# Layer 1's scan: projection weight tiles run whole in six of a group's ten steps

## What was changed

The halves of a weight tile, which were spread over all ten steps of a group, are put together: both halves of tile m run behind one step. Steps 2, 4, 7 and 9 have none. The first half of the next group's tile 0, which ran behind step 9 of the group before (and at the end of the head), now runs behind step 0 with the second half.

```diff
-        half_at = {0: ((1, 0, 1), (1, 1, 0)), 1: ((1, 1, 1),), 2: ((1, 2, 0),), 3: ((1, 2, 1),), 4: ((1, 3, 0),),
-                   5: ((1, 3, 1), (1, 4, 0)), 6: ((1, 4, 1),), 7: ((1, 5, 0),), 8: ((1, 5, 1),), 9: ((2, 0, 0),)}
+        unit_at = {0: 0, 1: 1, 3: 2, 5: 3, 6: 4, 8: 5}
...
                     half(g, m, 1)
                     if m >= 4:
                         turn(g, m - 4)
-                half(nxt(g), 0, 0)
...
-                    for by, m, hh in half_at[n]:
-                        if more >= by:
-                            half(nxt(g, by), m, hh)
+                    if more and n in unit_at:
+                        for hh in range(2):
+                            half(nxt(g), unit_at[n], hh)
```

## The program it belongs to

```
def odd_mixer(h, s0, w_in, conv_w, conv_b, dt_bias, a_log, d_skip, norm_w, w_out):
    z, xbc, dt_raw = split_last(h @ w_in, ODD_COLS)          # the projection
    xbc = jax.nn.silu(centred_dwconv(xbc, conv_w, conv_b))   # 3 taps
    xs, bm, cm = split_last(xbc, (C_INNER, C_BC, C_BC))
    y = xs * d_skip[:, None]
    for d in range(N_DIR):
        ...
        yd, sd = ssd_chunkwise(xs, dt, a, bm, cm, s0[:, d])  # reversed in time for d == 1
        y = y + yd
    y = rms_norm(y * silu(z), norm_w)
    return y @ w_out, jnp.stack(st, 1)
```

## Where the time went without the edit

| what | value |
|---|---|
| time, median of 3 runs | 2574.51 us (2572.98 to 2578.35) |
| profiled execution: its time, its span | 2581.07 us, 2579.3 us |
| busy over the span: PE, DVE, ACT | 2339.9, 1327.4, 885.6 us |
| chain that ended last, by engine | PE 77%, DVE 16%, DMA 3% |
| chain, the projection's matmuls (L2459) | 11% of the span |
| granted TensorE clock, whole span | 0.949 |
| L2459's matmuls, first and last start | 1410.7 and 1891.2 us |

### One profiled run, no edit

The page is one execution under the profiler, slowest core; times in us unless marked ns, Lnnn a source line. Parts: engine busy times, 40 slices in busy tenths (PEclk is TensorE's granted clock), DMA queues, the critical chain, the costliest instruction groups (busy, mean ns, idle before and its releaser), DMA issues.

```text
span 2579.3 us, 49764 instructions
## 1 busy us (share of the span) xinstructions
PE 2339.9 (91%) x21286; PEld 2187.7 (85%) x21286; DVE 1327.4 (51%) x2499; ACT 885.6 (34%) x1796; POOL 0.2 (0%) x4
## 2 busy tenths in 40 slices
PE   5999877799978999999985999999987999999998
PEld 4999763588868899999983988888867989999997
DVE  5543274566564533334224588888886353333422
ACT  3322323233332422223123566666654142221312
POOL 0000000000000000000000000000000000000000
PEclk8999786799999999999996999999998999999999
DMA  6222364200001222222225333333352222222222
GB/s 235 75 74 74 115 213 136 55 7 3 3 7 44 64 74 74 74 74 68 68 92 173 88 105 101 105 101 101 99 197 89 74 66 74 74 74 74 65 71 78
DMA packets 320945, 221.97 MB, mean 86 GB/s; under 512 B 11644, under 2 KB 305114, under 8 KB 320474
## 3 DMA queue, kind: packets, MB, share of 16 engines
q1 hardware_dynamic: 261744, 182.97, 23.3%
q10 hardware_dynamic: 58986, 35.85, 4.7%
HBM read 210.46 MB, written 8.34 MB: 85 GB/s over the span
## 4 chain that ended last, share of the span: by engine, by line
PE 77%; DVE 16%; DMA 3%; ACT 2%; issue 2%; ACTq 0%; DVEq 0%; SPq 0%
PE bank L280 50%; PE bank L2459 11%; PE bank L1432 2%; DMA ring<-in_mod_w_dram 1%; DVE arena L1672 1%; PE bank L1531 1%; PE bank L335 1%; DVE ring_low L2552 1%; PE bank L2494 1%; PE bank L1549 1%; PE bank L2498 1%; DVE arena L1674 1%; DVE arena L634 1%; DVE arena L635 1%; DVE w_split L289 1%
## 5 line engine op out<-in xcount | busy, mean ns | idle before, releaser
L289 DVE TENSOR_TENSOR w_split<-ring,w_split 128x1024 fp32r<-128x1024 f32 (+1 forms) x192 | 230.6, 1202 | 654.5 <-ACT w_split L286 654.3
L280 PE MATMUL bank<-shifted_high,w_split 128*128 128x320 f32 (+1 forms) x2816 | 538.0, 313 | 10.5 <-DVE shifted_low L2085 10.5
L280 PEld LDWEIGHTS bank<-shifted_high,w_split 128*128 128x128 f32 x2816 | 448.1, 190 | 11.0 <-issue 11.0
L286 ACT ACTIVATE w_split<-ring 128x1024 fp32r<-128x1024 f32 (+1 forms) x192 | 199.6, 1041 | 700.6 <-PE bank L280 344.4
L280 PE MATMUL bank<-wide_high,w_split 128*128 128x320 f32 x1920 | 370.9, 313 | 30.2 <-DVE wide_low L1931 13.8
L280 PEld LDWEIGHTS bank<-wide_high,w_split 128*128 128x128 f32 x1920 | 307.9, 191 | 34.5 <-issue 24.5
L280 PE MATMUL bank<-shifted_low,w_split 128*128 128x320 f32 (+1 forms) x1408 | 323.0, 310 | 0.0
L280 PE MATMUL bank<-narrow_high,w_split 128*128 128x320 f32 x1280 | 245.3, 313 | 14.4 <-DVE narrow_low L762 7.1
L280 PEld LDWEIGHTS bank<-shifted_low,w_split 128*128 128x128 f32 x1408 | 240.8, 191 | 0.0
L280 PE MATMUL bank<-wide_low,w_split 128*128 128x320 f32 x960 | 221.6, 312 | 0.0
L280 PEld LDWEIGHTS bank<-narrow_high,w_split 128*128 128x128 f32 x1280 | 203.5, 190 | 17.1 <-issue 10.0
(11 more groups left out here) (437 smaller groups left out, 3095.2 us busy)
## 6 DMA issues: line engine op xcount, KB each, us to landing
ring<-in_ffn_w_in_dram SPq DMA_DIRECT2D x88, 512.0 KB, 3.8
ring<-in_mod_w_dram SPq DMA_DIRECT2D x80, 512.0 KB, 4.7
ring<-in_od_w_in_dram SPq DMA_DIRECT2D x48, 512.0 KB, 4.0
arena<-cumulative_decays ACTq DMA_DIRECT2D x80, 256.0 KB, 3.5
ring<-in_ev_w_in_dram SPq DMA_DIRECT2D x32, 512.0 KB, 3.8
ring<-in_ffn_w_out_dram SPq DMA_DIRECT2D x32, 512.0 KB, 3.8
arena<-in_mod_w_dram SPq DMA_DIRECT2D x4, 2048.0 KB, 23.2
ring<-in_od_w_out_dram SPq DMA_DIRECT2D x16, 512.0 KB, 3.9
```

Source lines behind the costliest of these rows:

```text
L280: mm = E.matmul(bank[:, 2 * pr + b, 0:HT + more * b], w_split[:, ws, w, k, :], r(k)[:, b * HT:(b + 1) * HT + more * b], start=st and n == ...
L286: return A.activation(w_split[:, ws, 0, 0:kt], ring[:, s, 0:kt], ACT.Copy)
L289: return V.tensor_tensor(w_split[:, ws, 1, 0:kt], ring[:, s, 0:kt], w_split[:, ws, 0, 0:kt].bitcast(F32), ALU.subtract)
```

## Expected

The prediction took TensorE to bound the stretch, narrowly (busy 61.49 of 63 us, VectorE 52.61). Waits of +2.1 and +1.5 us less 0.8 us gave +2.8 us a group, over seven groups about +19 us: 2593.5 us, range 2583 to 2603.

## Timing with the edit

New time over old: 1.0155, so slower.

The changed kernel took 2616.02 us (median of 4 runs, 2615.0 to 2619.31), the kernel before, beside it, 2576.28 us: 39.7 us more, a ratio of 1.0155 (95% interval 1.0139 to 1.0171).

What follows compares the result with a forecast made beforehand.

Steps and rivals of the forecast that it cites:

- The two waits: Behind step 4 the wait becomes 3.15 us, 2.1 us more; at a group's end 1.8 us, 1.5 us more.
- string of VectorE's work: From step 2's update to step 5's operand, 14.4 us: update, two convolutions, one low part, two steps' weights, in order.
- ahead of step 3: After step 2, left without projection work, the next operand is long ready, so no added wait was forecast.
- The hand-overs: Four fewer changes between projection and scan per group, estimated from the gaps at 0.2 us each, saving 0.8 us.
- +2.8 us a group: Net of 2.1 us behind step 4 and 1.5 us at the group's end, less 0.8 us for fewer changes.
- Steps 7 and 8: Between steps 7 and 8, the tile behind step 6 gives VectorE enough time; no added wait was forecast.
- The rival: VectorE keeps ahead, both waits vanish, 2.2 us a group saved, near 2559 us; chance 0.07 of faster by over 0.2%.

## Afterwards

### Why the prediction had the direction right and the size wrong

The forecast was 19 us slower; the kernel became 39.7 us slower. The main cause is that two steps lost the projection work that had covered VectorE's work: behind step 4 and at the end of a group TensorE now stands idle until VectorE has the next step's weights, and after the longer of these waits it runs at half its clock for some microseconds. With only these two places put back to halves the kernel took 2579.92 us, 36.1 us of the loss gone.

Per group, the period went from 62.64 to 68.27 us, 5.63 us more. The wait behind step 4 rose from 1.07 to 3.28 us (+2.21), that at the group's end from 0.30 to 1.93 us (+1.63). The slow clock took 2.57 us: step 5 needed 3.13 us, and 1.72 with the wait ahead of it filled by matmuls that nobody reads; the tile behind it needed 8.15 us, and 6.99 so. These make 6.41 us; the 0.78 us above 5.63 are what fewer changes between projection and scan saved.

**The two waits.** The prediction argued that step 5's weights come at the end of a string of VectorE's work, 14.4 us after it begins step 2's update, and so the wait would be 3.15 us; and 1.8 us at the group's end, by the same reading. Both were right within 0.15 us, so the direction was not luck. In the changed kernel the string again takes 14.4 us. That VectorE's list sets the wait was shown by moving one convolution of 2.6 us behind step 5's weights: the wait fell from 3.28 to 0.67 us. No wait came ahead of step 3, as the prediction said.

**The hand-overs.** The prediction took off 0.8 us for four fewer changes between projection and scan, an estimate of 0.2 us each for which it showed no row. By difference it fits: 0.78 us above, and 0.75 us with both waits filled, where the clock plays no part (62.64 + 2.21 + 1.63 - 65.73). With both places put back there are two fewer changes, and they come to 0.33 us (62.64 + 0.81 for a wait ahead of step 8 - 63.12). No run measured a change by itself.

**The step that failed: the sum had no term for the clock.** It ended at "+2.8 us a group" and priced every matmul after the waits at full speed. The terms that it had sum to 3.06 us by measurement, 21 us for seven groups, which the forecast range of 2583 to 2603 us would have held. What was left out is the granted clock: it fell to 0.50, 1.2 GHz, in six of the seven waits of 3.28 us behind step 4, and 1.4 us behind the first of them, and stayed there until the tile behind step 5 was under way. With idle time in both waits filled by matmuls that nobody reads, the clock stayed at 1.00, the period fell to 65.73 us, and the kernel took 2600.64 us, 15.4 us less than without them and inside the forecast range.

The Trainium skill ("TensorE: Matmul & The Clock Gate", section "What's actually happening") says that half speed is the default state, that activity releases it, and that there are two levels. The trace agrees: 0.50 behind the wait, 1.00 from some microseconds of matmuls on.

**Steps 7 and 8.** The prediction held that the tile behind step 6 leaves VectorE time enough for step 8's weights. In the changed kernel it does, but only because the wait at step 5 has already held TensorE back. With tile 3 alone put back as two halves, a wait of 0.8 us appeared ahead of step 8, and with one convolution a step later in VectorE's list one of 1.36 us; the chain then runs through VectorE alone from the end of step 2 to step 8. In the kernel before, half a tile stood behind step 7 and there was no such wait; no run put that half alone back.

**The rival.** The prediction's other way, that VectorE would keep ahead and the waits vanish, ending near 2559 us, did not happen: VectorE's update of a step waits for TensorE's products of that step (4.06 us at step 2 in the trace of the changed kernel), and the weights of later steps stand behind that update in its list, so it cannot run ahead of an uncovered step.

What stays open is why the clock fell after some waits of 1.93 us and not after others. Of six such waits at group ends it fell after none in the changed kernel, after three with only the wait behind step 4 filled (0.88 against 1.00 over like stretches of 14 us), after one with tile 3 put back as halves and after two with the convolution moved.

### What to carry to other kernels

Where two engines alternate, look at the length of one engine's string between two hand-overs, not at its busy share: VectorE was busy for 76% of the group in the changed kernel (52.24 of 68.46 us), less than TensorE, and still ended the waits. Read from the timeline when each operand is ready, and compare it with when the other engine arrives, for each step that loses its cover. Then, when a new wait leaves TensorE idle for a few microseconds, ask what the clock does after it; here that cost about 2.6 us a group, two thirds of the 3.84 us of added waiting.

### What the runs showed of the hardware that was not expected

A wait of 3.28 us ended with the granted clock at 0.50, and step 5 and the tile behind it took about 2.6 us longer for it. Filling that wait moved the fall: behind 1.93 us of idle time the clock stayed at 1.00 at all six group ends of the changed kernel and fell to 0.50 at three of six with the wait behind step 4 filled, so the length of the wait alone did not decide. Adding 31 matmuls that nobody reads to each of seven groups (20 in the longer wait, 11 in the shorter) took the kernel from 2616.02 to 2600.64 us.
